# Full-width selection matrices for the chunk shift, and modulation biases without matmuls, in a one-core hybrid layer

### Which function is being tuned?

```python
def trunk_layer(x, cvec, p, rope=None, ctx=None):
    sh1, sc1, g1, sh2, sc2, g2 = modulation(cvec, p['w_mod'], p['b_mod'])   # silu(cvec) @ w_mod + b_mod, 6 x 1024
    h = modulate(x, p['norm1'], sh1, sc1)
    u, c_q, c_kv, k_rope = jnp.split(h @ p['w_in'], IN_SPLITS, axis=-1)
    ssm_out, ssm_state = s5_mixer(u, p, ...)        # u: 128 tokens x 32 groups x 16 channels, 64 states
    ...                                             # latent attention with 8 heads
    mix = jnp.concatenate([ssm_out, attn], axis=-1) @ p['w_out']
    x = x + g1 * mix
    h2 = modulate(x, p['norm2'], sh2, sc2)
    x = x + g2 * peer(h2, p['w_query'], p['sub_keys'], p['u_table'], p['v_table'])
```

### What was edited?

`shifted` uses one matmul of 128 output partitions for each offset, with a selection matrix that is a window into a zero-padded pattern; the pattern is loaded by a DMA of its own into space of `modrow` that is free at that time. The bias matmuls of mod1 and mod2 are dropped. The biases of g1 and g2 are brought by DMA into a spare row beside the products and are picked up by the selector that spreads the row; those of shift and scale of the second norm are added by VectorE where it copies the columns. The g1 rows of the first group are spread later in TensorE's order.

```diff
@@ sync engine
-            sp.dma_start(brow[0:12, :], b_mod).then_inc(brow_in, 16)
+            sp.dma_start(brow[0:4, :], b_mod[0:4]).then_inc(brow_in, 16)
+            sp.dma_start(spots.rearrange("p b n -> p (b n)"), spots_in).then_inc(spots_here, 16)
...
             for n in range(ORDER["mod2a.0"], ORDER["mod2b.0"]):
                 load(PAGES[n][0])
+                if PAGES[n][0] == "mod2a.1":
+                    wait_emptied(sp, "mq1")
+                    for j in range(2):
+                        sp.dma_start(modrow[32 * j + 2:32 * j + 3, 1, :], b_mod[4 + j:5 + j]).then_inc(g1_bias_in, 16)
...
             for n in range(ORDER["mod2b.0"], len(PAGES)):
+                if PAGES[n][0] == FIRST_QUERY:
+                    wait_emptied(sp, "mq2b")
+                    for j in range(2):
+                        sp.dma_start(brow[32 * j + 2:32 * j + 3, :], b_mod[10 + j:11 + j]).then_inc(g2_bias_in, 16)
                 load(PAGES[n][0])
@@ tensor engine
-                if k == (KD - 3, 0)[q]:
-                    bias(q, range(4))
+                if q == 0 and k == KD - 3:
+                    bias()
...
-                if i == 0:
-                    for j in range(2):
-                        pe.matmul(out[32 * j:32 * j + 32, :], ident[:, 8 + j0 + j:9 + j0 + j].to_broadcast([P, 32]), brow[:, :],
-                                  start=False, stop=False, tile_position=(0, 32 * j))
...
-                if v in ("sc2", "g2"):
-                    column = pair_sel[:, 2 * half + g:2 * half + g + 1]
+                if v == "g2":
+                    pe.wait_ge(g2_bias_in, 2 * 16)
+                    column = pair_sel[:, at_:at_ + 1]
                 else:
-                    column = ident[:, j + g:j + g + 1]
+                    pe.wait_ge(g1_bias_in, 2 * 16)
+                    column = g1_sel[:, at_:at_ + 1]
...
-            def shifted(out, c, moving):
+            def shifted(out, moving):
                 for j in range(4):
-                    for low in range(2):
-                        for e in range(2):
-                            for high in range(2):
-                                q = 64 * e + 32 * high
-                                mm = pe.matmul(out[q:q + 32, 64 * j:64 * j + 64], pad[:, 2 * j + e, 16 - 16 * low:48 - 16 * low],
-                                               moving(2 * high + low), start=low == 0, stop=low == 1, tile_position=(0, q))
+                    for t in range(STEP):
+                        mm = pe.matmul(out[:, 64 * j:64 * j + 64], spots[:, j, 48 - 16 * t:176 - 16 * t], moving(t),
+                                       start=t == 0, stop=t == STEP - 1)
...
             y_spread(3)
-            wait_emptied(pe, "mq1")
-            for half in range(2):
-                spread_row("g1", 0, half)
             pair_step("a", 0)
             pair_step("a", 1)
             probs_turned(0, 0)
             probs_turned(0, 1)
+            for half in range(2):
+                spread_row("g1", 0, half)
             pe.wait_ge(yg_ready, 1)
             gate_projection(0, (0, 1, 2, 3))
@@ vector engine, for each half of the columns of the second norm
-                    step(dve.tensor_copy(bcol[:, :, ks], sc[:, 0:G, :, 2 + half]))
+                    tt(bcol[:, :, ks], sc[:, 0:G, :, 2 + half], b2col[:, 1:2, ks].to_broadcast([P, G, 4]), ALU.add)
...
-                    step(dve.tensor_copy(bcol[:, :, ks], sh[:, 0:G, :, 2 + half]))
+                    tt(bcol[:, :, ks], sh[:, 0:G, :, 2 + half], b2col[:, 0:1, ks].to_broadcast([P, G, 4]), ALU.add)
@@ host
-def padded_identity():
-    out = np.zeros((P, 8, 48), np.float32)
-    for b in range(8):
-        out[16 * b:16 * b + 16, b, 16:32] = np.eye(16, dtype=np.float32)
-    return out.reshape(P, 8 * 48)
+def row_spots():
+    out = np.zeros((4, 2, SP_, 4, 176), np.float32)
+    for j in range(4):
+        for e in range(2):
+            out[j, e, :, j, 48 + 64 * e:64 + 64 * e] = np.eye(SP_, dtype=np.float32)
+    return out.reshape(P, 4 * 176)
```

More of the change, by code:

```diff
@@ L60 @@
 PAGES += [("query1.0", 6), ("query1.1", 7), ("query2.0", 1), ("query2.1", 14), ("query3.0", 8), ("query3.1", 9)]
+FIRST_QUERY = "query1.0"
 ORDER = {name: n for n, (name, _) in enumerate(PAGES)}
@@ L127, with layer @@
 CONSTS = [("ccol", KD * G), ("lam", 3 * DT), ("h0", 4 * DT), ("dcol", NC), ("n1col", KD), ("n2col", KD), ("qncol", 3), ("kvcol", 2),
-          ("iota", TOPK), ("chunk", SL), ("ident", P), ("phase", P), ("pad", 8 * 48), ("rope", 2 * ROPE)]
-def layer(nc, x_prompt, x_sample, consts_in, powers_in, w_mod01, w_mod2, b_mod, w_in_u, w_in_qkv, bmat, cmat,
+          ("iota", TOPK), ("chunk", SL), ("ident", P), ("phase", P), ("b2col", 2 * KD), ("rope", 2 * ROPE)]
+def layer(nc, x_prompt, x_sample, consts_in, powers_in, w_mod01, w_mod2, b_mod, spots_in, w_in_u, w_in_qkv, bmat, cmat,
           w_glu, w_uq, kv_norm, w_ukv, w_out, w_query, keys, uv_table,
@@ L167, in layer @@
         consts = sb("consts", [P, sum(n for _, n in CONSTS)])
-        small = sb("small", [P, 804])
+        small = sb("small", [P, 808])
         psum = ctx.enter_context(nc.psum_tensor("psum", [P, 8, 512], F32))
@@ L178, in layer @@
         iota, chunk_no, ident = cut["iota"], cut["chunk"], cut["ident"]
-        pad = cut["pad"].rearrange("p (b n) -> p b n", b=8)
+        b2col = cut["b2col"].rearrange("p (v k) -> p v k", v=2)
+        spots = modrow[:, 1:3, :].rearrange("p a n -> p (a n)")[:, 0:4 * 176].rearrange("p (b n) -> p b n", b=4)
         phase = cut["phase"].rearrange("p (t m) -> p t m", t=STEP)
@@ L194, in layer @@
         hlast = part(2 * DT)
-        pair_sel = part(4)
+        pair_sel, g1_sel = part(4), part(4)
         acol, bcol = part(G * KD).rearrange("p (g k) -> p g k", g=G), part(G * KD).rearrange("p (g k) -> p g k", g=G)
@@ L302, in layer @@
         mod_used = sem("mod_used")
-        consts_here, powers_in_, x_in, b_in, c_in, brow_in, late_in = (
-            sem(n) for n in ("consts_here", "powers_here", "x_in", "b_in", "c_in", "brow_in", "late_in"))
+        consts_here, powers_in_, x_in, b_in, c_in, brow_in, late_in, spots_here, g1_bias_in, g2_bias_in = (
+            sem(n) for n in ("consts_here", "powers_here", "x_in", "b_in", "c_in", "brow_in", "late_in", "spots_here",
+                             "g1_bias_in", "g2_bias_in"))
         kvb_in, keys_in, fn_in, cache_in = (sem(n) for n in ("kvb_in", "keys_in", "fn_in", "cache_in"))
@@ L451, in arrived, with bias @@
                 pe.wait_ge(landed[at_], 16 * sum(where == at_ for _, where in PAGES[:ORDER[name] + 1]))
-            def bias(q, js):
+            def bias():
                 pe.wait_ge(brow_in, 16)
-                for j in js:
-                    pe.matmul(bank(f"mq{q}")[32 * j:32 * j + 32, :], ident[:, 4 * q + j:4 * q + j + 1].to_broadcast([P, 32]), brow[:, :],
+                for j in range(4):
+                    pe.matmul(bank("mq0")[32 * j:32 * j + 32, :], ident[:, j:j + 1].to_broadcast([P, 32]), brow[:, :],
                               start=False, stop=False, tile_position=(0, 32 * j))
@@ L472, in quad_step @@
                     pe.sem_inc(mod_used, 1)
-                if k == (KD - 3, 0)[q]:
-                    bias(q, range(4))
+                if q == 0 and k == KD - 3:
+                    bias()
             def pair_step(s, i):
-                name, j0 = f"mq2{s}", 2 * "ab".index(s)
+                name = f"mq2{s}"
                 out = start(name) if i == 0 else bank(name)
@@ L491, in pair_step @@
                     pe.sem_inc(mod_used, 1)
-                if i == 0:
-                    for j in range(2):
-                        pe.matmul(out[32 * j:32 * j + 32, :], ident[:, 8 + j0 + j:9 + j0 + j].to_broadcast([P, 32]), brow[:, :],
-                                  start=False, stop=False, tile_position=(0, 32 * j))
             def spread_row(v, g, half):
                 n = 2 * VEC[v] + half
-                name, j = f"row_{v}_{g}_{half}", 32 * (n % 4)
-                if v in ("sc2", "g2"):
-                    column = pair_sel[:, 2 * half + g:2 * half + g + 1]
-                else:
-                    column = ident[:, j + g:j + g + 1]
+                name, at_ = f"row_{v}_{g}_{half}", 2 * half + g
+                if v == "g2":
+                    pe.wait_ge(g2_bias_in, 2 * 16)
+                    column = pair_sel[:, at_:at_ + 1]
+                else:
+                    pe.wait_ge(g1_bias_in, 2 * 16)
+                    column = g1_sel[:, at_:at_ + 1]
                 out = start(name)
@@ L546, in input_chunked @@
                 out = start(f"Us_{c}")
-                finish(shifted(out, c, lambda s: uT[:, :, c, s::STEP]), f"Us_{c}")
+                if c == 0:
+                    pe.wait_ge(spots_here, 16)
+                finish(shifted(out, lambda t: uT[:, :, c, t::STEP]), f"Us_{c}")
             def kernels():
@@ L569, in toeplitz @@
                 for c in range(2 * half, 2 * half + 2):
```

(10 more changed lines are left out.)

### What does the profiler show before the change?

How to read it: one execution, slowest core, us unless ns; L and a number is a source line. 1 busy time by engine, 2 the same in 40 slices (tenths; PEclk the granted TensorE clock), 3 DMA queues, 4 the chain that set the end, 5 groups by cost and what they waited for, 6 DMA issues and landing times. The chain is left out here.

```text
span 900.8 us, 11334 instructions
## 1 busy us (share of the span) xinstructions
PE 722.4 (80%) x3937; PEld 370.7 (41%) x3937; DVE 589.2 (65%) x1256; ACT 333.5 (37%) x981; POOL 364.2 (40%) x335
## 2 busy tenths in 40 slices
PE   3898898998885788689987859858985987597874
PEld 0585664663462335457742324213322322242221
DVE  7978311367669666884996596479649745954544
ACT  3412144116452424243353435325333433443331
POOL 4329600024432353245556426433652644264410
PEclk9999899999997799889999979998997999799998
DMA  9955156667997699999999999999999999999992
GB/s 367 398 198 188 49 182 292 239 218 315 423 363 278 248 423 419 367 348 406 422 419 422 422 421 422 421 422 420 422 422 420 423 421 423 419 423 420 422 421 101
DMA packets 45665, 320.94 MB, mean 356 GB/s; under 512 B 5340, under 2 KB 6044, under 8 KB 7592
## 3 DMA queue, kind: packets, MB, share of 16 engines
q0 software_dynamic: 36864, 268.45, 72.8%
q1 hardware_dynamic: 8376, 51.59, 14.6%
q10 hardware_dynamic: 368, 0.18, 0.1%
HBM read 318.97 MB, written 1.23 MB: 355 GB/s over the span
## 5 line engine op out<-in xcount | busy, mean ns | idle before, releaser
L812 PE MATMUL psum<-mem 128*128 128x512 f32 x928 | 457.4, 629 | 138.5 <-ACT mem L1185 138.2
L1464 POOL DMA_INDIRECT mem<-uv_table,small x256 | 296.5, 1158 | 380.4 <-PE psum L812 274.9
L1797 DVE CUSTOM_DVE_ANT_0 mem<-mem,h 128x1024 f32<-128x1024 f32 x256 | 308.6, 1225 | 182.1 <-DMA mem<-uv_table,small 177.9
L812 PEld LDWEIGHTS psum<-mem 128*128 128x128 f32 x928 | 170.5, 197 | 393.7 <-ACT mem L1185 242.2
L1174 ACT ACTIVATE small<-small 128x1 f32<-128x1 f32 x256 | 51.8, 202 | 323.2 <-DVE small L1797 317.2
L1185 ACT ACTIVATE mem<-consts,small 128x128 f32<-128x128 f32 x232 | 93.2, 402 | 7.7
L1179 ACT ACTIVATE small<-small 128x1 f32<-128x1 f32 x256 | 75.4, 294 | 24.2 <-ACT small L1174 0.7
L759 PEld LDWEIGHTS psum<-hT,mem 128*128 128x128 f32 x480 | 59.6, 199 | 14.4 <-issue 14.4
L759 PE MATMUL psum<-hT,mem 128*128 128x128 f32 x480 | 59.9, 283 | 3.5 <-ACT mem L1097 3.5
L1383 POOL TENSOR_SCALAR small<-small 128x1 f32<-128x1 f32 (+1 forms) x9 | 4.3, 474 | 115.6 <-DVE small L1696 63.5
L1810 DVE SCALAR_TENSOR_TENSOR modrow<-mem,small,modrow 128x1024 f32<-128x1024 f32 x23 | 29.6, 1285 | 17.2 <-ACT small L1179 17.2
(11 more groups left out here) (221 smaller groups left out, 677.5 us busy)
## 6 DMA issues: line engine op xcount, KB each, us to landing
mem<-w_mod SPq DMA_DIRECT2D x24, 1024.0 KB, 8.5
mem<-w_query SPq DMA_DIRECT2D x8, 1024.0 KB, 9.3
mem<-w_out SPq DMA_DIRECT2D x4, 1024.0 KB, 8.5
mem<-uv_table,small POOLq DMA_INDIRECT x256, 17.5
mem<-w_in_u SPq DMA_DIRECT2D x2, 1024.0 KB, 14.4
mem<-w_in_qkv SPq DMA_DIRECT2D x2, 1008.0 KB, 10.8
mem<-w_ukv SPq DMA_DIRECT2D x1, 1024.0 KB, 8.0
mem<-w_glu SPq DMA_DIRECT2D x1, 1024.0 KB, 5.0
```

The costliest lines, as they stand in the source:

```text
L812: mm = pe.matmul(bank(f"acc_{g}_{half}"), diag[:, pick % DEEP, :], row_of(pick)[:, D + 512 * half:D + 512 * half + 512], start=first, stop ...
L1464: pool.indirect_dma_start(row_of(pick), None, uv_table, bass.IndirectOffsetOnAxis(ap=idx[:, pick:pick + 1], axis=0)).then_inc(row_landed[R ...
L1797: dve.tensor_tensor_reduce(out=row[:, 0:D], in0=row[:, 0:D], in1=h[:, pick // PICKS, :], scale=1.0, scalar=0.0, op0=ALU.mult, op1=ALU.add, ...
```

### How fast was the old version?

| | |
|---|---|
| median of 3 runs | 898.08 us (897.29 to 901.3) |
| profiled execution, own time | 902.62 us |
| its span | 900.8 us |
| PE busy, matmul records | 722.4 us (80%), 3937 |
| PE weight loads | 370.7 us (41%), 3937 |
| DVE / ACT / POOL busy | 589.2 / 333.5 / 364.2 us |
| mean granted TensorE clock | 0.944 |
| expert gathers, first and last issue | 188.3 and 861.7 us |
| HBM | 355 GB/s over the span |

### What was predicted before the run?

TensorE was taken to bound the kernel before 205 us, with DMA engines 0.98 busy from 300 us on. Terms 0.6 + 5 + 1.8 - 1.0 - 1.0 - 1 = +4.4 us, perhaps 4 arriving, gave 902 us, range 893 to 913.

### Did it help?

The kernel now needs 1.7% more time.

| | before | after |
|---|---|---|
| first comparison, median | 899.69 us (4 runs) | 915.39 us (913.98 to 916.79, 4 runs) |
| ratio, 95% interval | | 1.0169 (1.0122 to 1.0216) |
| second comparison, median | 901.01 us (7 runs) | 914.92 us (912.82 to 915.89, 4 runs) |
| ratio, 95% interval | | 1.0148 (1.0122 to 1.0174) |
| profiled execution, own time / span | 902.62 / 900.8 us | 913.98 / 912.2 us |

The account below looks back on a forecast made before the run.

Parts of the forecast that it names:

- one of 64 columns should cost some 70 ns, an estimate by halving and adding a little: Chunk shift (`shifted`) on the full array: 2.2 us a call, +0.6 us for four input calls, +5 us for four Toeplitz calls.
- bad case: Chunk shift: 128-column weight loads keep 117 ns a record, eight calls cost some 12 us more, time 914 us; no chance given.
- The term of 1 us for less idle time without a releaser: TensorE: fewer instructions shrink idle time without a releaser, up to 2.90 us at a time, by about 1 us.
- The 1.8 us for the g1 rows moved behind mod2a's pages: Before the gate projection: g1 rows, 1.12 us each, no longer fill the wait for mod2a's pages; +1.8 us.
- The bias matmuls of mod1 and pair b, 1 us each given back: mod1 and pair b: removed bias matmuls, 1.04 and 1.03 us, lie on the path; -1.0 us each.
- Those of pair a: Pair a: removed bias matmuls, 1.98 us, end just where the next page lands, so they give nothing.
- The claim that TensorE's delay before 205 us moves the end almost one for one: From 40 to 205 us TensorE is busy most of the time; delays or advances there move the end almost one for one.

### Why was the prediction wrong?

**The main cause.** The selection matmuls of the chunk shift went from four 32-column tiles, whose work overlapped, to the full array, where a record took 113 to 124 ns instead of 15.5 to 32 ns. Put alone into the kernel before, the wide matmuls cost 1.0104 (1.0077 to 1.0131), 10.7 us by the medians; with the narrow ones back in the changed kernel the ratio was 1.0028 (0.9996 to 1.006). The whole change was 1.0148 (1.0122 to 1.0174) where 902 us, 1.004, had been forecast, and 915 us lies outside the range of 893 to 913.

**The step that failed: "one of 64 columns should cost some 70 ns, an estimate by halving and adding a little".** A record of 128 moving columns came every 117 ns and one of 256 every 232 ns, and the forecast drew the line down to 64 moving columns. On the full array the line stops at about 113 ns:

| moving operand | four tiles of 32 | two tiles of 64 | full array |
|---|---|---|---|
| 64 contiguous (Toeplitz), ns a record | 15.5 | 31 | 113 |
| the same, times tiles | 62 | 62 | 113 |
| 64, every fourth token (input), ns a record | 32 | 62 | 124 |
| the same, times tiles | 129 | 123 | 124 |
| 64 contiguous in the input calls | | 32 | |
| 128 contiguous (Toeplitz) | | | 117 |

In the Toeplitz calls the full array took 113 ns for 64 and 117 ns for 128 moving columns, so the moving columns do not set the pace there. The load of 128 weight columns does, as the single loads in the trace of the kernel before bear out (behind the first bar stand their busy time in us and the mean length of one in ns):

```profile
L619 PEld LDWEIGHTS psum<-h,consts 128*32 128x32 f32 x128 | 1.9, 110 | 0.5 <-issue 0.3
...
L710 PEld LDWEIGHTS psum<-late 128*64 128x64 f32 x16 | 0.9, 137 | 0.1
...
L719 PEld LDWEIGHTS psum<-yb,mem 128*128 128x128 f32 x64 | 7.4, 192 | 1.0 <-issue 1.0
```

They grow by about 0.85 ns a weight column (110, 137 and 192 ns for 32, 64 and 128), which makes some 109 ns for 128 columns, an estimate from these three rows and close to the 113 ns. With tiles each one takes 62 ns a record, for 32 and for 64 output columns alike and about half of the 117 ns of 128 moving columns, so there the moving columns pace, and two or four tiles run side by side. The Trainium skill, "TensorEngine Tiling (Array Packing)", section "Key Properties", says that tiles can load weights and multiply in parallel; the 15.5 ns of four tiles agree.

The input calls meet a second limit: a tile needs 123 to 129 ns when it reads every fourth 32-bit number, and contiguous reading halved the two-tile call from 3.94 to 2.08 us. The Trainium skill, "Advanced Engine Details and Errata", section "SBUF Cachelines", has lines of 16 bytes and a penalty when each access goes to another line, as a step of four 32-bit numbers does; the halving agrees. This limit set the pace of the four narrow tiles already (32 ns a record against 15.5 ns), which is why an input call became only 1.9 times as long and a Toeplitz half 3.6 times. On the full array it adds little, 124 ns against 113 ns; contiguous reading on the full array was not run.

So the eight calls went from 12.4 to 30.4 us, +18.0 us where the forecast had +5.6. The forecast's bad case named the weight load, with 117 ns a record and 914 us as the result, and stood just outside its range. That 914 comes so near to 915 is in part luck: it has TensorE 16 us late before the expert rows, and the first product of a gathered row was 8.2 us late. The next paragraphs say what gave time back, and the last one what was added later.

**The term of 1 us for less idle time without a releaser: too small, and not for the reason given.** In the first 150 us this idle time fell from 7.7 us (1.39, 2.78, 0.61 and 2.90, leaving out the 0.3 us at the first input projection) to 2.56 us. It was 2.69 us with the wide matmuls alone in the kernel before, and 8.4 us with narrow matmuls and the bias matmuls gone, so the wide matmuls took it away and not the missing bias matmuls. The largest one before, 2.90 us, stood inside the carried part of y, and the work behind it ran at a lower clock: a group of 64 records took 3.33 us there and takes 2.03 us now, with the granted clock at 1.00 (113 to 121 us) instead of 0.67 (105 to 114 us). The lag of 12.6 us behind the Toeplitz halves had so shrunk to 6.8 us at the first group's attention queries: 2.9 us by the idle time, the other 2.9 us by the pace of the work. Why the idle time vanished is not settled. It always stood inside runs of short records, 12 to 40 ns apart, which would fit a limit on how fast instructions are supplied, but no run tests that. In this place it stays with narrow matmuls (2.50 us), is 1.13 us with two column tiles, and is gone with the wide ones.

**The 1.8 us for the g1 rows moved behind mod2a's pages: the size was right beside narrow matmuls, and it was 3.5 us beside the wide ones; the clock was left out.** With narrow matmuls and the late rows, the way from the last y spread to the gate projection took 11.5 us against 9.7 us before. With wide matmuls it took 12.0 us with the late rows and 8.5 us with the early ones. With the wide matmuls and the rows in their old place TensorE's wait was 0.96 us and then 0.40 us, the granted clock was 1.00 and the steps of pair a took 1.06 us; with the rows behind, it idled 3.53 us, the clock was 0.50 to 0.57 from 144.4 to 149 us, and the steps took 1.65 and 1.93 us and the transposes 1.97 instead of 1.09 us. The kernel before had the rows early too and still ran its steps of pair a in 1.72 and 2.05 us, at a clock of 0.56 to 0.65. So the early rows alone do not keep the clock up. With them the same way took 9.7 us at that clock and 8.5 us at the full one, which is most of the difference between 1.8 and 3.5 us.

**The bias matmuls of mod1 and pair b, 1 us each given back: nearly held.** The two steps of mod1 with their bias took 2.71 us before and 1.86 us without it, the step of pair b 1.84 and 1.12 us, so the terms were 0.9 and 0.7 us. Those of pair a gave nothing, as forecast: from the first to the second step are 2.42 us before and 2.70 us after. With narrow matmuls in the changed kernel the first row product started 1.5 us earlier than before (192.7 against 194.2 us): 1.0 us came before the first Toeplitz half, 1.6 us in the carried part of y (2.50 us idle instead of 2.90, and 2.33 instead of 3.33 us for 64 records), 0.7 us at pair b, and 1.8 us for the rows stand against them.

**The claim that TensorE's delay before 205 us moves the end almost one for one: too small.** The changed kernel was 8.2 us late at the first row product and 11.4 us late at the last ones. A further 2 to 6 us arise, most of it between the 16th and the 96th of the 256 products, in all five variants that read the reference's tokens, the one with narrow matmuls too (1.5 us early at the first product, 1.6 us late at the end). All are set against one profiled execution of the kernel before, and none of the runs tells where the time comes from. It may be part of why the rest of the change shows a ratio of 1.0028 while its front part is faster. This stays open.

### What carries over to other kernels?

Fewer matmuls are no gain where narrow ones run side by side: compare the work in records times their measured pace. Here a full-array matmul with 64 moving columns was paced by its weight load (113 ns a record), so either give it more moving columns (merging two tiles took 3.5 us from each Toeplitz half, and 8.5 us from the kernel by the medians) or cut it into column tiles. Neither was as fast as the four narrow tiles before: 906.5 us, and 911.1 us in one run, against 900.7 us. And a pace read at 128 and 256 columns is not to be drawn down to 64 without a row at that size; the lengths of the weight loads in the same trace show where the line ends.

### What did the runs show of the hardware that was not expected?

- Reading every fourth 32-bit number as the moving operand doubled a tile's time: 62 against 32 ns a record on two column tiles.
- A record of the full array cost 113 ns with 64 moving columns and 117 ns with 128.
- A denser TensorE stage ran at a higher clock than the same stage with idle time in it: 1.00 against 0.91 from 95 to 131 us. Of the 18 us some 3 us came back that way (estimate from the lag, above).
- Beside the wide matmuls, filling an idle time of 3.5 us with 2.2 us of small work gave 3.5 us: without it the next steps of 1.06 us took 1.65 to 1.93 us. In the kernel before, the same small work stood there and the steps took 1.72 to 2.05 us, so it is no sure means.
